# Output and down layers turned to tokens on partitions, with the down rows between the gate and up tiles

**Trace summary.** The page is one execution under the profiler, slowest core; times in us unless marked ns, Lnnn a source line. Parts: engine busy times, 40 slices in busy tenths (PEclk is TensorE's granted clock), DMA queues, the critical chain, the costliest instruction groups (busy, mean ns, idle before and its releaser), DMA issues.

```text
span 572.8 us, 8327 instructions; the slowest of 8 cores (558.4 to 572.8 us)
## 1 busy us (share of the span) xinstructions
PE 478.7 (84%) x3338; PEld 370.7 (65%) x3338; DVE 343.4 (60%) x706; ACT 207.0 (36%) x380; POOL 107.0 (19%) x143
## 2 busy tenths in 40 slices
PE   7798998999989999999999999799896100585685
PEld 2698985689579999999999998476334100111122
DVE  0768788754577877779775655944226129963402
ACT  3733339865464444444454343513211001000100
POOL 2301010000000111111110013100002722775800
PEclk9799999999999999999999999999598555878997
DMA  8999961047238999999998777967062993999980
GB/s 238 284 277 292 294 214 48 2 166 228 73 92 269 289 302 306 292 301 305 311 298 267 275 242 236 329 184 262 1 220 71 326 284 112 291 326 320 320 292 15
DMA packets 37030, 132.51 MB, mean 231 GB/s; under 512 B 4392, under 2 KB 4776, under 8 KB 36832
## 3 DMA queue, kind: packets, MB, share of 16 engines
q0 software_dynamic: 18848, 69.58, 38.1%
q1 hardware_dynamic: 18000, 62.35, 34.6%
q10 hardware_dynamic: 144, 0.06, 0.1%
HBM read 131.81 MB, written 0.16 MB: 230 GB/s over the span
## 4 chain that ended last, share of the span: by engine, by line
PE 62%; DVE 11%; DMA 8%; POOL 7%; another core or an unknown queue 5%; ACT 4%; issue 3%; DVEq 0%; POOLq 0%; ACTq 0%
PE psum L861 11%; PE psum L863 11%; PE psum L862 11%; PE psum L1017 4%; PE psum L1018 4%; PE psum L1019 4%; POOL v_rows L531 3%; DMA v_rows<-down_experts,expert 3%; POOL u_rows L531 3%; DMA ada_slots<-w_ada 3%; PE psum L1050 3%; PE psum L962 2%; PE psum L1211 2%; PE psum L828 2%
## 5 line engine op out<-in xcount | busy, mean ns | idle before, releaser
L861 PE MATMUL psum<-x_high,w_high 128*128 128x256 f32 (+1 forms) x592 | 169.3, 286 | 8.7 <-DVE x_low L1292 3.4
L862 PE MATMUL psum<-x_low,w_high 128*128 128x256 f32 (+1 forms) x592 | 167.6, 283 | 0.0
L863 PE MATMUL psum<-x_high,ring_low 128*128 128x256 f32 (+1 forms) x592 | 167.6, 283 | 0.0
L1244 DVE TENSOR_TENSOR ring_low<-ring,w_high 128x1024 fp32r<-128x1024 f32 x96 | 117.0, 1220 | 38.1 <-ACT w_high L591 38.0
L591 ACT ACTIVATE w_high<-ring 128x1024 fp32r<-128x1024 f32 x96 | 101.2, 1055 | 67.4 <-PE psum L863 37.2
L861 PEld LDWEIGHTS psum<-x_high,w_high 128*128 128x128 f32 x592 | 112.4, 190 | 14.3 <-issue 11.0
L863 PEld LDWEIGHTS psum<-x_high,ring_low 128*128 128x128 f32 x592 | 112.6, 190 | 0.0
L862 PEld LDWEIGHTS psum<-x_low,w_high 128*128 128x128 f32 x592 | 112.0, 189 | 0.1
L1211 PE MATMUL psum<-v_rows,weighted 128*32 128x512 f32 x128 | 54.2, 709 | 62.8 <-DVE weighted L1709 42.0
L1211 PEld LDWEIGHTS psum<-v_rows,weighted 128*32 128x32 f32 x128 | 11.0, 122 | 105.5 <-issue 47.6
L515 POOL DMA_DIRECT2D ada_slots<-w_ada x46 | 24.4, 530 | 254.4 <-DVE modv L1275 254.4
(11 more groups left out here) (250 smaller groups left out, 498.8 us busy)
## 6 DMA issues: line engine op xcount, KB each, us to landing
ring<-weights SPq DMA_DIRECT2D x110, 512.0 KB, 6.1
ada_slots<-w_ada POOLq DMA_DIRECT2D x48, 512.0 KB, 6.4
late<-weights POOLq DMA_DIRECT2D x12, 512.0 KB, 9.9
ring<-weights_q SPq DMA_DIRECT2D x8, 384.0 KB, 3.5
bias<-bias_line POOLq DMA_DIRECT2D x3, 512.0 KB, 12.3
small_sb<-small POOLq DMA_DIRECT2D x1, 1536.0 KB, 10.2
resid<-x_t SPq DMA_DIRECT2D x4, 272.0 KB, 8.2
consts<-const POOLq DMA_DIRECT2D x1, 860.0 KB, 4.7
```

Source lines behind the costliest of these rows:

```text
L861: nc.tensor.matmul(b[:, 0:n], cut_cols(high, c), xh, start=(c == 0), stop=False)
L862: nc.tensor.matmul(b[:, 0:n], cut_cols(high, c), xl, start=False, stop=False)
L863: ins = nc.tensor.matmul(b[:, 0:n], cut_cols(low, c), xh, start=False, stop=(c == DC - 1))
L1244: nc.vector.tensor_tensor(ring_low[:, u % RING, :], ring[:, u % RING, :], w_high[:, u % HIGHS, :].bitcast(F32), ALU.subtract).then_inc(s[" ...
```

**Starting point.**

| what | value |
|---|---|
| time, median of 3 runs | 575.13 us (571.13 to 576.38) |
| profiled execution, span of its slowest core | 572.8 us |
| TensorE busy / VectorE busy / ScalarE busy | 478.7 / 343.4 / 207.0 us |
| output layer | 119.5 to 146 us of the span |
| norms after it | 146 to 162.5 us |
| gate and up | 162.5 to 287 us |
| down | 287 to 353 us |
| norms after it | 353 to 371 us |
| chain that ended last | TensorE 62%, VectorE 11%, DMA 8% |

**Reference program.**

```python
def rms_norm(x, g):
    y = x * lax.rsqrt(jnp.mean(x * x, axis=-1, keepdims=True) + EPS)
    return y * g

# first block, D = 1024, D_FF = 2816 = 22 chunks of 128
mix = jnp.concatenate([sliding_window(...), forgetting(...)], axis=-1)
h = h + rms_norm(mix @ w_out, ln_post_mix)                 # output layer
gu = rms_norm(h, ln_pre_ffn) @ w_gate_up                   # gate and up
ff = (jax.nn.silu(gu[..., :D_FF]) * gu[..., D_FF:]) @ w_down   # down
x = (h + rms_norm(ff, ln_post_ffn))[:, N_META:]

# second block
mod = silu(c) @ w_ada + b_ada                              # 6 x 1024, w_ada 1024 x 6144
h = rmsnorm(x) * (1 + sc_a) + sh_a
proj = h @ w_in_2                                          # queries, keys, values, latents
...                                                        # attention, output, then 32 experts a token
```

**Change tried.** The output and down layers take the activations of 128 tokens as the stationary operand and 512 columns of the weights as the moving one. Their results lie with tokens on partitions, in two halves of 128 tokens and four PSUM banks. The residual stream is loaded again in this layout, with the gains repeated on all partitions. Sums of squares run along the free axis with an accumulator. The last factor of each pair of norms goes into a diagonal matrix, by which TensorE turns the rows back to features on partitions. The output layer's first token half runs up to three tiles ahead of its second; the tile order of the feed-forward part becomes gate j, up j, down j-2. The ring has 10 slots and the high parts 6, and the modulation takes two rows with each j until they are done. A core's own 32 columns of the residual are picked by TensorE. Buffers are laid out anew. The norm's functions of before (`add_normed`, `layer_input`, `x_highs`) are taken out.

```diff
-RING = 8
-HIGHS = 4
+RING = 10
+HIGHS = 6
 LEAD = 3
+OUT_LAG = 3
+DOWN_LAG = 2
...
+FFN_ORDER = [(kind, j - DOWN_LAG * (kind == 2)) for j in range(FC + DOWN_LAG) for kind in range(3)
+             if 0 <= j - DOWN_LAG * (kind == 2) < FC]
...
+TURN_BANKS = ((4, 0), (5, 0), (6, 0), (6, 1), (7, 0), (7, 1), (0, 0), (0, 1))
+TURN_GROUPS = ((0,), (1,), (2, 3), (4, 5), (6, 7))
...
             for j in range(2, N_ADA):
+                if j == ADA_EARLY:
+                    pool.dma_start(resid[:, :, :], x_rows).then_inc(s["rows_landed"], 16)
+                    pool.dma_start(gains[:, 0, :], gain_rows[0:1, :].broadcast_to([P, D])).then_inc(s["rows_landed"], 16)
+                    pool.dma_start(gains[:, 1, :], gain_rows[1:2, :].broadcast_to([P, D])).then_inc(s["rows_landed"], 16)
...
+            def mixed_high(u):
+                q, half = u % 4, u // 4
+                act.wait_ge(s["mixed_set"], u + 1)
+                c, cols = slice(2 * q, 2 * q + 2), slice(half * P, (half + 1) * P)
+                nc.scalar.activation(x_high[:, c, cols], mixed[:, c, cols], ACT.Copy).then_inc(s["x_high_set"], 1)
...
-            def take_outputs(r0, last_tile):
-
-                for j in range(DC):
-                    evacuate(last_tile(j), lin_out[:, j, :], bank[(r0 + j) % 4][:, 0:N2])
-                    if j % 2:
-                        act.wait_ge(s["proj_evacuated"], r0 + j + 1 - N_QK1)
-                        square(squares[:, j - 1:j + 1, 0:N2], lin_out[:, j - 1:j + 1, :])
-
-            def resid_squares(before):
-                for q in range(4):
-                    act.wait_ge(s["resid_set"], before + q + 1)
-                    square(squares[:, 2 * q:2 * q + 2, 0:N2], resid[:, 2 * q:2 * q + 2, 0:N2])
-
-            all_features = (rstd, bank[7][:, 0:N2], N2, D)
-            take_outputs(R_OUT1, lambda j: T_OUT1 + j)
-            factors(all_features)
-            resid_squares(0)
-            factors(all_features)
-            x_highs(normed, N2, 0)
+                if u >= 3:
+                    mixed_high(u - 3)
+                if u == len(units) - 1:
+                    high_to(T_OUT1 + HIGHS)
+            high_to(T_FFN + 2)
+
+            def output_factor(k, half):
+
+                st = out_stats[:, k, half, :]
+                if half:
+                    act.wait_ge(s["tile_used"], (T_FFN, T_KV2)[k])
+                else:
+                    act.wait_ge(s["outputs_done"], k + 1)
+                nc.scalar.activation(unused[:, 2 * half, :], output_bank(half, 1), ACT.Square, accum_out=st[:, 6:7]).then_inc(s["out_squared"], 1)
+                act.wait_ge(s["out_gained"], 4 * k + 2 * half + 1)
+                step(nc.scalar.activation(unused[:, 2 * half + 1, :], output_bank(half, 0), ACT.Square, accum_out=st[:, 0:1]))
+                act.wait_ge(s["out_gained"], 4 * k + 2 * half + 2)
+                settle()
+                step(nc.scalar.activation(st[:, 1:2], st[:, 0:1], ACT.Ln, bias=st[:, 7:8], scale=1.0 / D))
+                settle()
+                nc.scalar.activation(st[:, 1:2], st[:, 1:2], ACT.Exp, scale=-0.5).then_inc(s["out_rstd_set"], 1)
+
+            def first_squares(k, half):
+
+                act.wait_ge(s["rows_added"], 4 * k + 2 * half + 1)
+                step(nc.scalar.activation(gained[:, half, 0:512], resid[:, half, 0:512], ACT.Square, accum_out=out_stats[:, k, half, 2:3]))
+
+            def rows_factor(k, half):
+
+                st = out_stats[:, k, half, :]
+                act.wait_ge(s["rest_squared"], 2 * k + half + 1)
+                settle()
+                step(nc.scalar.activation(st[:, 4:5], st[:, 2:3], ACT.Ln, bias=st[:, 3:4], scale=1.0 / D))
+                settle()
+                nc.scalar.activation(st[:, 5:6], st[:, 4:5], ACT.Exp, scale=-0.5).then_inc(s["rows_rstd_set"], 1)
+
+            def rows_factors(k):
+                output_factor(k, 0)
+                first_squares(k, 0)
+                output_factor(k, 1)
+                rows_factor(k, 0)
+                first_squares(k, 1)
+                rows_factor(k, 1)
+
+            rows_factors(0)
+            for group in TURN_GROUPS:
+                act.wait_ge(s["turned"], group[-1] + 1)
+                for c in group:
+                    nc.scalar.activation(x_high[:, c, 0:N2], turned(c), ACT.Copy, scale=vcols("pre_ffn")[:, c:c + 1]).then_inc(s["x_high_set"], 1)
...
             for j in range(FC):
-                high_to(T_FFN + 2 * j + LEAD + 1)
+                high_to(T_OF[GATE, j] + LEAD + 1)
                 if j >= 4:
                     act.wait_ge(s["ffn_low_set"], j - 3)
-                act.wait_ge(s["tile_used"], T_FFN + 2 * j + 1)
-                nc.scalar.activation(silu_sb[:, j % 4, :], bank[2 * (j % 4)][:, 0:N2], ACT.Silu).then_inc(s["silu_set"], 1)
-                high_to(T_FFN + 2 * j + LEAD + 2)
+                act.wait_ge(s["tile_used"], T_OF[GATE, j] + 1)
+                nc.scalar.activation(silu_sb[:, j % 4, :], bank[4 + 2 * (j % 2)][:, 0:N2], ACT.Silu).then_inc(s["silu_set"], 1)
+                high_to(T_OF[GATE, j] + LEAD + 2)
                 if j:
                     ffn_rounded(j - 1)
+                if j >= DOWN_LAG:
+                    high_to(T_OF[DOWN, j - DOWN_LAG] + LEAD + 1)
...
+            def output_rows(t, x_h, x_l, half, first, last):
+
+                high, low = split_tile(t)
+                for x, w, begin, end in ((x_h, high, first, False), (x_l, high, False, False), (x_h, low, False, last)):
+                    for at in (0, 512):
+                        ins = nc.tensor.matmul(flat[:, half * D + at:half * D + at + 512], x, w[:, at:at + 512], start=begin, stop=end)
+                if half:
+                    ins.then_inc(s["tile_used"], 1)
+                elif last:
+                    ins.then_inc(s["outputs_done"], 1)
+
+            def attention_out(c, half):
+                if c % 2 == 0:
+                    pe.wait_ge(s["x_low_set"], X_OUT1 + 4 * half + c // 2 + 1)
+                cols = slice(half * P, (half + 1) * P)
+                output_rows(T_OUT1 + c, x_high[:, c, cols], x_low[:, c, cols], half, c == 0, c == DC - 1)
...
-            for j in range(DC):
-                linear(R_OUT1 + j, T_OUT1 + j, N2, 1 if j == 0 else None)
-                if j in (3, 5, 7):
-                    sum_pair((j - 3) // 2, N2)
-            sum_pair(3, N2)
-            stay_warm(bank[5], 4)
-            for q in range(4):
-                sum_pair(q, N2)
-            stay_warm(bank[5], 3)
-
+                if u == len(units) - 1:
+                    pe.wait_ge(s["scores_read"], len(units))
+                    attention_out(0, 0)
+                if u == len(units):
+                    attention_out(1, 0)
+                    attention_out(2, 0)
+
+            for c in range(OUT_LAG, DC + OUT_LAG):
+                if c < DC:
+                    attention_out(c, 0)
+                attention_out(c - OUT_LAG, 1)
+
+            def turn_rows(k, half):
+
+                pe.wait_ge(s["diag_set"], 2 * k + half + 1)
+                for c in range(DC):
+                    ins = nc.tensor.matmul(turned(c)[:, half * P:(half + 1) * P], resid[:, half, c * P:(c + 1) * P], diag[:, half, :], start=True, stop=True)
+                    if half:
+                        ins.then_inc(s["turned"], 1)
+
+            stay_warm(bank[7], 3)
+            turn_rows(0, 0)
+            stay_warm(bank[1], 1)
+            turn_rows(0, 1)
+
+
+            def down_rows(j, half):
+                if half == 0:
+                    pe.wait_ge(s["ffn_low_set"], j + 1)
+                cols = slice(half * P, (half + 1) * P)
+                output_rows(T_OF[DOWN, j], ffn_high[:, j % FFN_SLOTS, cols], ffn_low[:, j % FFN_SLOTS, cols], half, j == 0, j == FC - 1)
 
             for j in range(FC):
-                for side in range(2):
-                    if side == 0 and j >= 4:
-                        pe.wait_ge(s["ffn_act_set"], j - 3)
-                    layer(bank[2 * (j % 4) + side], T_FFN + 2 * j + side, N2, 2 if j + side == 0 else None)
-            pe.wait_ge(s["ffn_act_set"], FC)
-            for j in range(DC):
-                b = bank_free(R_DOWN + j)
-                for f in range(FC):
-                    if j == 0:
-                        pe.wait_ge(s["ffn_low_set"], f + 1)
-                    n = j * FC + f
-                    high, low = (cut_cols(a, n % DC) for a in split_tile(T_DOWN + n // DC))
-                    nc.tensor.matmul(b[:, 0:N2], high, ffn_high[:, f, :], start=(f == 0), stop=False)
-                    nc.tensor.matmul(b[:, 0:N2], high, ffn_low[:, f, :], start=False, stop=False)
-                    ins = nc.tensor.matmul(b[:, 0:N2], low, ffn_high[:, f, :], start=False, stop=(f == FC - 1))
-                    if n % DC == DC - 1:
-                        ins.then_inc(s["tile_used"], 1)
-                if j in (3, 5, 7):
-                    sum_pair((j - 3) // 2, N2)
-            sum_pair(3, N2)
-
-
```

(154 more changed lines are left out.)

271 lines of the change are left out of this document (118 added, 153 removed).

**After the run.** The kernel now needs 1.5% more time.

The kernel became slower: 582.39 us (median of 14 runs, 579.65 to 587.34) against 573.92 us of the kernel before (median of 14, 570.32 to 590.49). The ratio is 1.0151, with a 95% interval of 1.0122 to 1.0181. The profiled execution spans 582.1 us on its slowest core, core 7; that of before spanned 572.8 us, on core 7 too.

A forecast was written before the change was run, and what follows sets the result against it. TensorE was taken to set the time over both changed stretches. Savings of 25 us (norms 7 and 8, wide products 5, sums 5) minus charges of 5 gave about 20 us off 575: 555 us, range 543 to 566.

The forecast's parts named there:

- First norms: Norm chain after the output layer, 16.50 us before: less serial work behind the last matmul, 9 to 10 us left, 7 us saved.
- Second norms: Norm chain after the down layer, 18.00 us before: less serial work behind the last matmul, 9 to 10 us left, 8 us saved.
- Wide products: Output and down layers: matmuls twice as wide with half the weight loads save half of a guessed 10% of 92 us, 5 us.
- The sums across partitions: Output and down layers: six groups of sums, 0.86 us each, leave their midst, another 5 us saved.
- Modulation rows: One stream with the weight tiles, 317 GB/s over the first 19 groups: late rows delay weight remainders, 3 us charged.
- The way to a slower kernel: VectorE stands at modulation row pairs, TensorE waits 1.3 us in each of 22 groups: 29 us lost, 585; slower by over 1%: 0.05.
- Query weights: Behind the shorter norm, the query weights may wait about 2 us more, a charge.

**Why the prediction was wrong.**

A gain of about 20 us, to 555 us, was forecast, and a loss of 8.5 us was measured (573.92 to 582.39 us, ratio 1.0151).

**The main cause was not among the terms.** The prediction priced the output layer by its own products and left out the last turns of the attention loop, where the change makes the high and low halves (ScalarE's rounded part and VectorE's remainder) of three more weight tiles. VectorE takes its instructions in order, and these stand in front of the softmax division of the last attention unit: 3.31 us of waiting for ScalarE and 3.50 us of work. TensorE idled 4.47 us for the division, and its granted clock then stood at 0.50 for the next 9.80 us, the length of attention's end and the first output tiles. With these halves one turn of the loop later and nothing else changed, the stage from the last score product to the last output product fell from 40.1 to 31.5 us (33.5 before the change) and the kernel from 1.0151 to 0.9951 of the kernel before (interval 0.9891 to 1.0011). That is 2.0 points, 11.5 us and more than the whole loss; 8.6 us of them lie in this stage. It is not the only cause: the picks of the own residual, below, lost 6.8 us of their own, and the second norms gave nothing. With 8.6 us for the halves, 8.4 between the 8 us forecast and the 0.4 lost in the second norms, and 4.8 for the picks beyond the 2 us charged at their place, these three make 22 of the 28.5 us between forecast and result, by an estimate from the stages. The rival, that the output products woven into the attention were the delay, fell: with them moved behind the loop the stage took 42.5 us and the kernel 1.0158. The page "Perfetto Trace Analysis" of the Trainium skill, section "Tensor Engine Instruction (MATMUL, LD_WEIGHTS)", calls VectorE's and ScalarE's queues strictly first in, first out. The trace agrees: the last exponential that the division needs ended at about 116.4 us (116.01 and 0.40), and the division began at 122.50 us.

**First norms, 7 us saved: right in kind, and 5.7 us in size.** From the last output product to the last low half, 17.5 us became 11.8.

**Second norms, 8 us saved: wrong.** They took 18.3 us before and 18.7 after. The step that failed is that both pairs of norms were priced alike, with a first token half three tiles ahead and only the first chunk behind the turn. In the output layer the first half's results are complete 5.5 us ahead of the second's (147.7 and 153.2 us), in down, where it runs two tiles ahead, only 2.8 us (354.4 and 357.2 us), while the first half's chain takes 4.3 us on VectorE (354.57 to 358.9) and the second's comes behind it on the same engine. TensorE's turns of the first token half, in the first and in the second pair:

```profile
157.85 2.05 PE L1088 MATMUL psum<-diag,resid 128*128 128x128 f32 x16 [2.06 <-DVE diag L1534]
363.31 3.78 PE L1088 MATMUL psum<-diag,resid 128*128 128x128 f32 x16 [3.39 <-DVE diag L1534]
```

The second ran at a granted clock of 0.50, the first at 1.00. On core 7 the second pair took 7.5 us longer than the first: 1.3 up to the start of this turn, 2.5 from there to the start of the second half's turn (the half clock), and 3.7 from there to the last low half, as the low halves of block two need two dependent passes for each chunk, 6.8 us for all. This split is read from one trace. A run bears on the clock alone: with seven instead of three warming products, the output tiles' halves one turn later and the modulation rows at an even pace, the turn took 2.00 us and the stage 16.5.

**Wide products, 5 us saved: about 3 by estimate.** The guess was that weight loads, busy all the time, set the pace. In the output layer 78 products of 512 columns took 18.23 us, 234 ns each, which is 117 for 256 columns. Products of 256 columns had followed each other at 118 to 119 ns in gate and up (1046 in 123.92 us), a layer that did not change, but at 122 ns in down and 120 in output. By an estimate from these spacings, 528 products in down and 192 in output, 3 us are saved. Whether that comes of half as many loads was not taken by itself; a full row of loads beside a full row of products was for the most part overlap. The page "TensorE: Matmul & The Clock Gate" of the Trainium skill, section "Back-to-back issue gap", gives the isolated gap as the columns over 2.4 GHz and 2.5 ns, 109 and 216 ns here, and about 131 ns at 512 columns for a sustained stream of loads and products. The trace agrees with the isolated gap on the proportion, and is 8% above its level; it does not agree with the sustained figure.

**The sums across partitions, 5 us: gone, but what they gave is not shown.** No run took them alone. Four of the six groups stood between the products of a layer before (two in output, two in down, 0.86 us each), and the third of each layer right behind its last product. With the halves of the three output tiles one turn later, the stage up to the last output product, which had held two of the groups, ended 2.0 us sooner than before the change (31.5 against 33.5 us).

**Modulation rows, a charge of 3 us: right in kind, too small.** Spread over all 22 groups they gave the kernel 1.0070 instead of 1.0151 (4.6 us; intervals 1.0011 to 1.0130 and 1.0122 to 1.0181) and a feed-forward part of 187.2 us, where five kernels with the paired rows took 188.2 to 193.8, and the kernel before 191.2. Though the chain that ended last went 20% through these rows, TensorE waited only 5.8 us on core 7 for low halves that came late. One reading behind the charge was wrong: the 5.58 us taken for VectorE's wait is a transfer on the chain that ended last; for that row VectorE itself waited 0.46 us, and never more than 2.4 in that stretch:

```profile
283.85 1.23 DVE L1275 CUSTOM_DVE_ANT_0 ada_slots<-ada_slots,cond 128x1024 f32<-128x1024 f32 x1 [0.46 <-DMA ada_slots<-w_ada]
```

**The way to a slower kernel: luck.** The forecast's strongest way to the other side gave 585 us, close to the 582.39 measured, through 1.3 us of waiting for late low halves in each of 22 groups, 29 us in all. The waits were 5.8 us in 4 places, so the number came close by another mechanism.

**Query weights, a charge of 2 us: wrong in kind.** There was no such wait. In its place stand 32 instructions of TensorE that pick the core's own residual, in one piece of 5.23 us, where VectorE had done this beside the path before; the forecast gave them nothing. The stage from the last low half of the second norms to the first query product went from 11.2 to 18.0 us. With one chunk of eight picked it took 12.1 us, with all picked twice 25.6.

So the layout did bring the first norms' gain. Three steps of order around it, mended together (the three output tiles' halves one turn later, the modulation rows at an even pace, seven warming products instead of three), gave 565.83 us, 0.9912 of the kernel before (interval 0.987 to 0.9955), with the picks still on the path. They do not add up in full, as the first two shorten the same waits of TensorE for late low halves (6.2 us in the changed kernel, 2.4 with the later halves alone, 0.9 with the even pace alone, 0.8 with all three, medians over the 8 cores). Why the later halves shorten them stays open.

**What to carry to other kernels.**

When a change makes buffers deeper, look at where each engine's queue now prepares the extra buffers: work made ahead of need, in front of the one small operation that another engine waits for, can cost its own length and then a half clock behind it, as it did here. Compare the queues of both kernels at the borders of the changed stage, not within it alone. And before a gain is claimed for fewer instructions, ask which of two overlapped streams sets the pace, and compare with the pace of the very layer that is changed.

**What was not expected of the hardware.**

- An idle time of 4.47 us of TensorE was followed by 9.80 us at a granted clock of 0.50; one of 3.39 us, after warming, by 5.90 us at 0.50. So these two cost about twice their length. One of 2.06 us, ahead of the first norms' turn, left it at 1.00 in that stage on all 8 cores; with the output tiles' halves one turn later the same idle time was followed by a slower turn on 6 of 8 (on core 7 3.32 us at 0.58, the stage 13.4 us for 11.8). The length of the idle time alone did not decide it.
- The picks move only 32 columns each, yet 32 instructions took 5.23 us, 163 ns each, and with the picks issued twice 64 of them took 13.65 us, 213 ns each. TensorE's granted clock was 0.73 from 376.40 to 382.97 us, though TensorE was busy all the time, and the half of full for some products behind the picks (0.21 us each for 0.12). For the 64 it was 0.50 throughout. With one chunk of eight picked it stayed at 1.00 there on core 7 (372.9 to 384.7 us).
- The share of the chain that ended last (20% on the modulation rows) overstated what they cost: 20% of 582.1 us is 116 us, and an even pace took 20 us off VectorE's waits for them (32.4 to 12.0, medians over the 8 cores) and 4.6 us off the kernel (1.0151 to 1.0070 of 573).
